# First half of the down projection in PSUM banks 4 to 7, with a wait of its own for each unit

## The edit

Half 0 of the down projection is put into banks 4 to 7 and half 1 into banks 0 to 3, and the two readers of the banks (ScalarE's squares and VectorE's final scaling) follow. Half 0 is seeded right after the last up unit with no wait. Each unit of half 0 waits for the `ff_lo` tiles that it multiplies instead of all of them. The wait for the last `u_pad` and the seeding of half 1 come after the second unit of half 0.

```diff
+        def down_bank(half, t):
+            return NT * (1 - half) + t
...
-                    act.activation(r_row[:], ps[:, k], ACT.Square, accum_out=ssq[:, k:k + 1]
+                    act.activation(r_row[:], ps[:, down_bank(half, t)], ACT.Square, accum_out=ssq[:, k:k + 1]
...
-                    dve.scalar_tensor_tensor(y_out[:, t % Y_BUFS, cols], ps[:, NT * half + t], rinv[:, t:t + 1],
+                    dve.scalar_tensor_tensor(y_out[:, t % Y_BUFS, cols], ps[:, down_bank(half, t)], rinv[:, t:t + 1],
...
-            pe.wait_ge(s["up_pad"], 2 * KF + 4)
-            for half in range(2):
+            def seed_down(half):
                 for t in range(NT):
                     for c in range(4):
-                        mm(ps[:, NT * half + t, c * P:(c + 1) * P], xT[:, 4 * half + c, t * P:(t + 1) * P],
+                        mm(ps[:, down_bank(half, t), c * P:(c + 1) * P], xT[:, 4 * half + c, t * P:(t + 1) * P],
                            ident[:], c == 0, False, True)
-            pe.wait_ge(s["up_ok"], KF + 2)
...
             def down_unit(half, n):
                 end = n == len(DOWN_K) - 1
-                nat_unit(U_DOWN + half * len(DOWN_K) + n, NT, ff_block, NT * half, DOWN_AT[n], DOWN_K[n], False, end,
-                         done=s["down_mm"] if end else None, loose=True)
-
-            for half in range(2):
-                for n in range(len(DOWN_K)):
-                    down_unit(half, n)
+                if half == 0:
+                    pe.wait_ge(s["up_ok"], DOWN_AT[n] + DOWN_K[n] + 2)
+                nat_unit(U_DOWN + half * len(DOWN_K) + n, NT, ff_block, down_bank(half, 0), DOWN_AT[n], DOWN_K[n],
+                         False, end, done=s["down_mm"] if end else None, loose=True)
+
+            seed_down(0)
+            for n in range(len(DOWN_K)):
+                down_unit(0, n)
+                if n == 1:
+                    pe.wait_ge(s["up_pad"], 2 * KF + 4)
+                    seed_down(1)
+            for n in range(len(DOWN_K)):
+                down_unit(1, n)
```

## What the kernel has to compute

```python
D_MODEL, SEQ, D_FF, FFN_CONV = 1024, 512, 2816, 3
def conv_glu_ffn(h, w_up, conv_w, conv_b, w_down):
    u = causal_dwconv(h @ w_up, conv_w, conv_b)
    g, val = u[..., :D_FF], u[..., D_FF:]
    return (jax.nn.silu(g) * val) @ w_down

def reference(...):
    ...
    h = rmsnorm(x, norm_ffn_w[l])
    x = x + conv_glu_ffn(h, w_up[l], conv_ffn_w[l], conv_ffn_b[l], w_down[l])
    return rmsnorm(x, norm_final_w)
```

## Where the time went without the edit

| what | value |
| --- | --- |
| device time, three runs | 1186.0, 1187.63, 1191.26 us (median 1187.63) |
| span of the profiled execution | 1185.8 us |
| mean granted TensorE clock | 0.973 |
| TensorE matmul busy | 1082.0 us (91%) |
| VectorE busy | 646.0 us (54%) |
| ScalarE busy | 537.6 us (45%) |
| GpSimd busy | 417.1 us (35%) |

### Its profile

The page is one execution under the profiler, slowest core; times in us unless marked ns, Lnnn a source line. Parts: engine busy times, 40 slices in busy tenths (PEclk is TensorE's granted clock), DMA queues, the critical chain, the costliest instruction groups (busy, mean ns, idle before and its releaser), DMA issues.

```text
span 1185.8 us, 14478 instructions
## 1 busy us (share of the span) xinstructions
PE 1082.0 (91%) x5103; PEld 880.7 (74%) x5103; DVE 646.0 (54%) x817; ACT 537.6 (45%) x728; POOL 417.1 (35%) x129
## 2 busy tenths in 40 slices
PE   5999998888888998698999999999999999979997
PEld 4886876666777777567888887878777777768786
DVE  4442579657777778636421246447777777740002
ACT  5545423367666666454322245345545454521212
POOL 3424545421111222335534341334433343433531
PEclk9999999989999998699999999999999999989999
DMA  6323222311111111213432322133332323122231
GB/s 200 107 73 138 103 80 72 107 36 36 36 36 35 35 35 36 72 52 119 150 106 71 107 76 68 39 103 86 92 99 78 99 78 106 53 71 89 86 110 71
DMA packets 107245, 96.19 MB, mean 81 GB/s; under 512 B 4469, under 2 KB 92873, under 8 KB 106697
## 3 DMA queue, kind: packets, MB, share of 16 engines
q1 hardware_dynamic: 106345, 94.10, 25.4%
q10 hardware_dynamic: 864, 1.60, 0.4%
HBM read 93.55 MB, written 2.13 MB: 81 GB/s over the span
## 4 chain that ended last, share of the span: by engine, by line
PE 35%; DVE 25%; ACT 9%; issue 8%; DVEq 1%; DMA 1%; ACTq 0%; POOL 0%; SPq 0%; POOLq 0%
PE ps L1387 35%; DVE u_acc L1355 10%; DVE s_hi L1170 4%; DVE work L1169 2%; ACT w_hi L608 2%; ACT u_acc L961 1%; DVE u_acc L1363 1%; ACT work L750 1%; DVE s_lo L992 1%; DVE b_lo L992 1%; ACT work L746 1%; ACT L756 1%; DVE q_lo L995 1%; DVE u_pad L1350 1%; DVE p_hi L1180 1%
## 5 line engine op out<-in xcount | busy, mean ns | idle before, releaser
L510 POOL TENSOR_TENSOR w_lo<-w_raw,w_hi 128x2048 fp32r<-128x2048 f32 x80 | 372.1, 4652 | 510.7 <-ACT w_hi L608 482.1
L1387 PE MATMUL ps<-a_hi,w_hi 128*128 128x512 f32 (+1 forms) x648 | 255.2, 394 | 13.2 <-POOL w_lo L510 10.1
L1387 PE MATMUL ps<-a_lo,w_hi 128*128 128x512 f32 (+1 forms) x648 | 252.6, 390 | 0.0
L1387 PE MATMUL ps<-a_hi,w_lo 128*128 128x512 f32 (+1 forms) x648 | 252.5, 390 | 0.0
L608 ACT CAST w_hi<-w_raw 128x2048 fp32r<-128x2048 f32 x80 | 152.5, 1906 | 151.4 <-PE ps L1387 149.8
L1355 DVE SCALAR_TENSOR_TENSOR u_acc<-u_pad,par,u_acc 128x512 f32<-128x512 f32 x88 | 142.0, 1635 | 34.1 <-ACT u_acc L961 27.7
L1387 PEld LDWEIGHTS ps<-a_hi,w_hi 128*128 128x128 f32 (+1 forms) x648 | 121.1, 187 | 45.8 <-issue 17.9
L1387 PEld LDWEIGHTS ps<-a_hi,w_lo 128*128 128x128 f32 (+1 forms) x648 | 121.0, 187 | 26.4
L1387 PEld LDWEIGHTS ps<-a_lo,w_hi 128*128 128x128 f32 (+1 forms) x648 | 121.1, 187 | 25.7 <-issue 0.2
L1387 PE MATMUL ps<-w_hi,ff_hi 128*128 128x512 f32 x176 | 69.7, 396 | 1.1 <-POOL w_lo L510 1.1
L574 POOL TENSOR_TENSOR v_lo<-vx,v_hi 128x512 fp32r<-128x512 f32 x8 | 11.8, 1473 | 166.1 <-ACT v_hi L772 164.2
(11 more groups left out here) (279 smaller groups left out, 2095.0 us busy)
## 6 DMA issues: line engine op xcount, KB each, us to landing
w_raw<-in_w_in SPq DMA_DIRECT2D x44, 512.0 KB, 4.5
w_raw<-in_w_up SPq DMA_DIRECT2D x44, 512.0 KB, 4.7
w_raw<-in_w_down SPq DMA_DIRECT2D x20, 512.0 KB, 4.3
w_raw<-in_w_out SPq DMA_DIRECT2D x16, 512.0 KB, 4.3
seg<-acs_dram SPq DMA_DIRECT2D x4, 1024.0 KB, 7.0
w_raw<-in_w_mv SPq DMA_DIRECT2D x8, 512.0 KB, 4.4
w_raw<-in_w_mk SPq DMA_DIRECT2D x8, 512.0 KB, 4.5
w_raw<-in_w_mq SPq DMA_DIRECT2D x8, 512.0 KB, 4.4
```

Of the source, the lines that this page charges most:

```text
L510: pool.tensor_tensor(w_lo[:, parity], raw[:, parity], w_hi[:, parity].bitcast(F32), ALU.subtract).then_inc(s["w_lo_ok"], 1)
L1387: return pe.matmul(dst, stationary, moving, start=start, stop=stop, skip_group_check=loose)
```

## Timing with the edit

The edit saved 0.6% of the run time.

| | before | after |
| --- | --- | --- |
| device time, median of 9 runs | 1187.61 us | 1180.93 us |
| lowest and highest | 1184.85, 1191.26 us | 1178.2, 1184.14 us |
| span of the profiled execution | 1185.8 us | 1179.1 us |
| device time of that execution | not recorded | 1181.17 us |
| mean granted TensorE clock | 0.973 | 0.979 |

The ratio after to before is 0.994, with a 95% interval of 0.9923 to 0.9956: 0.6% faster, about 7 us.

The account below looks back on a forecast made before the run. TensorE was taken to bound the kernel's end, but not the up-to-down hand-over, where it waits for VectorE to empty banks. Half one was to end at 1109.0 against 1116.87; expected 1187.6 - 7.7 = 1180 us, range 1177 to 1184.

Parts of the forecast that it names:

- the new wait: Before the second down unit of half one: TensorE waits 3.0 us, until GpSimd finishes its low weights at 1049.3.
- the prediction's way to 1187 us: At the hand-over: earlier TensorE work slows VectorE, feeding of weights slips by the rest, leaving 1187 us; no separate chance given.
- the likeliest case: Whole kernel: about 1187.6 - 7.7 = 1180 us, with no clock drop behind the wait for low weights.
- 7.9 us saved: End of half one of the down projection: 1109.0 against 1116.87, which is 7.9 us less.
- a risk of 3 us: Behind the second unit's 3.0 us wait: the clock drops as after the 7.79 us idle, costing about 3 us again.
- instead of 12.4: Second down unit of half one: starts when its low weights end at 1049.3, the last up matmul having started at 1036.88.
- instead of 3.4: Each seeding of 32 records in half one: about 3.4 us, scaled from 37 records in 3.90 us at clock 1.00.
- instead of 5.6: First down unit of half one: 2 of 22 k tiles at 2.81 us each, so 5.6 us, until 1046.3.
- 7.7 us: Whole kernel: the saving subtracted from 1187.6 us to give the expected 1180 us.
- the case in which the clock falls: Whole kernel: 1183 us if the 3.0 us wait drops the clock, at a cost of about 3 us.
- "gap" of 6.6 us: Before the second unit of half two: a 6.6 us gap that shifts along with everything after half one.

## Looking back

### Why the prediction was right

**The main cause.** In the kernel before, TensorE had nothing to do from the end of the up projection until VectorE had emptied the last up banks, 7.79 us. Then it seeded eight banks in 9.92 us, the first 5.5 us of them at half clock, and the down units began 18.09 us after the start of the last up matmul. With the change the first seeding (3.49 us) and the first down unit (5.68 us) follow the last up matmul at once, at full clock. Between the start of the last up matmul and the second unit of the second half the kernel took 86.65 us before and 80.70 us after, which is 5.95 us less. Of these, 4.7 us are time without work: the seeding started 8.17 us after the last up matmul did, and now starts 0.22 us after it, with a new slot of 3.26 us before the second unit. Another 2.9 us are seeding that now runs at full clock (9.92 us against twice 3.49). The units of the first half take 1.7 us longer than before, nearly all of it by the half clock behind the new wait.

The medians moved by 6.7 us (ratio 0.994, 0.9923 to 0.9956). In the five changed kernels (this one and four variants of it), the shift of the median and that of the stretch in the one traced execution differ by up to 1.0 us, in either direction. The 0.7 us between 5.95 and 6.7 are within that, and no cause is shown for them.

**Both parts are needed, and neither brings the gain alone.** With the bank swap and early seeding, but all units waiting for the last `ff_lo` as before, the ratio was 1.0016 (1.0003 to 1.003) and that stretch took 87.89 us. With everything but the swap it was 0.9989 (0.9979 to 0.9998) and 86.71 us, so its trace shows none of the 0.1%. Two waits stood one behind the other: the last `u_pad` was written 8.1 us after the start of the last up matmul, the last `ff_lo` 17.9 us after it. In the kernel before, the 64 seed records at partly half clock just filled the time between the two; whoever takes away only one wait runs into the other, or keeps the order of the same work.

**The new wait was foreseen.** The prediction said that the second down unit would wait 3.0 us for its low weights, since ScalarE's cast for them comes in program order behind gate work that waits for VectorE. It was 3.09 us. That chain did not move: the last `ff_lo` ended 17.86 us after the start of the last up matmul before and 17.89 after, the low weights 12.46 and 12.51. The Trainium skill, in "SBUF — State Buffer", section "Who interferes with whom", says that a VectorE instruction with two SBUF inputs contends with a GpSimd instruction that reads SBUF, and that this contention is an exclusive lock. The trace agrees. While GpSimd's subtraction runs from 1044.03 to 1048.57, VectorE's first convolution step starts at 1044.80 and takes 4.31 us, to 0.54 us after the end of the subtraction, where its three companions take 0.75:

```profile
L1358 DVE SCALAR_TENSOR_TENSOR u_acc<-u_pad,par,u_acc x4: 744/750/4306, 1044.8 to 1050.8; 128x512 f32<-128x512 f32 x4
```

(The three durations are the lowest, the median and the highest of the four.) TensorE's earlier work made this no longer: the four steps took 6.75 us before and 6.76 after. So the prediction's way to 1187 us, a slower VectorE and late weights, did not come.

**One term was left out of the likeliest case.** The prediction summed 7.9 us saved and held the fall of the clock behind the new wait to be a risk of 3 us. The clock did fall, to half, for about 3.5 us, from some 1.3 us after the work had begun again. Its price was 1.6 us: the 240 matmuls of units two to six took 61.36 - 3.49 = 57.87 us, and 56.25 us (1048.64 to 1104.89) in the kernel that seeded the second half one unit earlier and kept the clock at 1.00. So the sum should have been 7.9 - 1.6 = 6.3. The last 0.3 us are small terms: the second unit began 12.65 us after the start of the last up matmul instead of 12.4, and the second seeding took 3.49 us instead of 3.4. The first seeding (3.49 us too) and the first unit (5.68 instead of 5.6) were longer too, but at no cost, since the wait behind them took that up.

That the forecast of 1180 us came so near to the measured 1180.93 is in part luck. It stood on 7.7 us and a clock that does not fall, where the trace shows 5.95 us; for the case in which the clock falls, which is the one that came, the prediction had 1183 us, because it priced the fall at about 3 us instead of 1.6. The medians happen to differ by 6.7 us, between the two. The waits and their order were foreseen rightly; the price of the clock was not.

**The wait and the clock are what is left.** With the second seeding put before the second unit, into the wait, the kernel took 1175.33 us (ratio 0.9904, 0.9888 to 0.9921) and the stretch 75.84 us. That is 4.86 us less than with the change, which is the slot of the wait and the price of the clock, 3.26 + 1.62 = 4.88. With the second half seeded in both places TensorE did 3.49 us of work for nothing, and the stretch was still 1.28 us shorter than with the change (79.42 us). The clock stayed at 1.00 where it stands at half behind the wait, so the half clock comes with the wait.

**A reading to be careful with.** The prediction spoke of a "gap" of 6.6 us before the second unit of the second half. The chain does show 1.98 us of ScalarE's cast (its "issue") and 4.60 us of GpSimd there, but TensorE runs the first, two-tile unit beside them; its own idle time was 1.11 us before and after. The chain of waits follows what came last, and does not say that the other engines stood still. The term is the same in both kernels, so it cost the sum nothing.

### What to carry to other kernels

At the hand-over of two matmul stages, list all waits between the last matmul of the one and the first of the other with the time at which each ends, and count a change only down to the next of them. Two waits in a row each hide the worth of removing the other: here 0.2% slower and 0.1% faster alone, 0.6% faster together. Put independent work (here the seeding) where the longest remaining wait is; the same 3.49 us of work one unit earlier were worth another 4.9 us, a third of it by the clock.

### What was not expected of the hardware

A wait of 3.09 us was enough to bring TensorE's granted clock from 1.00 to 0.50, that is from 2.4 to 1.2 GHz, and here the fall came when TensorE was at work again: the rows show 1.00 until 1050.0, 1.3 us after the second unit began, and 0.52 from there to 1053.5. In that time the start of one 512-column matmul was 0.43 us behind that of the one before, against 0.23 at 1.00. It is not always so late. In the kernel before, the clock fell while TensorE still stood in its 7.79 us of idle time, and stayed at half for the first 5.5 us of the seeding behind it:

```profile
1037.30:1040.00 2.70, 0.00 (x0) 0.00 (x0) 2.56 (x3) 0.12 (x1) 1.10 (x1) 1.00 0.11 11
1041.00:1045.00 4.00, 0.00 (x0) 0.00 (x0) 2.99 (x5) 2.67 (x3) 0.18 (x1) 0.50 0.49 183
```

With the bank swap alone it fell at the end of a wait of 3.04 us (0.95 is the mean over that wait). The idle times of 1.11 us later on are followed by rows at 1.00. The Trainium skill, in "TensorE: Matmul & The Clock Gate", Part 1, gives the clock gate that follows TensorE's activity two states, 1.2 and 2.4 GHz, and none between them. The rows agree: the windows that lie wholly in a slow stretch show 0.50, and 0.52 or 0.62 is what a window over its edge shows.
